# The first expert pair's gate products split around the second half of its gather, with the side products stored from ScalarE's queue and the eighth weight tile loaded sooner

### What is the reference?

```python
def expert_choice_moe(h, w_router, w_gate_e, w_up_e, w_down_e):
    b, s, _ = h.shape                                   # 1, 512
    cap = EC_CAPACITY * s // N_EXPERTS                  # 64 tokens of each of 16 experts
    affinity = jax.nn.softmax((h @ w_router).astype(jnp.float32), axis=-1)
    top_aff, idx = lax.top_k(jnp.swapaxes(affinity, 1, 2), cap)
    bidx = jnp.arange(b)[:, None, None]
    xe = h[bidx, idx]
    hid = jax.nn.silu(jnp.einsum('becd,edf->becf', xe, w_gate_e)) * jnp.einsum('becd,edf->becf', xe, w_up_e)
    ye = jnp.einsum('becf,efd->becd', hid, w_down_e)
    return jnp.zeros_like(h).at[bidx, idx].add(ye * top_aff[..., None].astype(ye.dtype))

for i in range(DEPTH):                                  # DEPTH = 2
    ...
    x = x + expert_choice_moe(rms_norm(x, g_moe[i]), w_router[i], w_exp_gate[i], w_exp_up[i], w_exp_down[i])
    ple_gate = jax.nn.sigmoid(rms_norm(x, g_ple[i]) @ w_ple_gate[i])
    x = x + ple_gate * (p[i] @ w_ple[i])                # p[i] @ w_ple[i]: the side products
```

### Which lines change?

It has five parts. The side products are kept where xs will lie, each is stored from ScalarE's own DMA queue right after the next has been copied, and ScalarE's writing of a half of xs waits for the four stores that read that half's place. Tile 8 is issued as soon as the side input has been split into its high and low parts, ahead of tiles 9 and 10, and no longer after all stores. The second half of the first pair's gather moves from ahead of that pair's gate products to between their two parts. TensorE gets short filler products (128x128 by 128x128, result not used) at three places: 7 after the transposes of x, 5 after the transposes of the slots, 5 after the first half of the gather.

```diff
+def keep_clock(pe, v, bank, n):
+
+    for _ in range(n):
+        pe.matmul(bank[:, 0:P], v.ident[:], v.ident[:], start=True, stop=True)
...
-        self.stored, self.loaded = v.sig("ple_product_stored"), v.sig("ple_product_loaded")
-        self.all_summed, self.all_copied, self.all_stored = self.summed.ge(KT), self.copied.ge(KT), self.stored.ge(16 * KT)
+        self.stored, self.loaded = [v.sig(f"ple_product_stored{i}") for i in range(2)], v.sig("ple_product_loaded")
+        self.all_summed, self.all_copied, self.half_stored = self.summed.ge(KT), self.copied.ge(KT), [s.ge(16 * TB) for s in self.stored]
...
-        self.kept = v.nc.alloc_sbuf_tensor_at(v.name("ple_products_kept"), [P, KT, S], F32, offset=v.ring_base)
+        kept = v.nc.alloc_sbuf_tensor_at(v.name("ple_products_kept"), [P, TB, 2, S], F32, offset=v.layer_base + 64 * 1024)
+        self.kept = [kept[:, kt % TB, kt // TB, :] for kt in range(KT)]
...
-        act.activation(self.kept[:, kt, :], self.banks[kt][:], ACT.Copy).then_inc(*self.copied.inc())
-
-    def store(self, sp):
-        for kt in range(KT):
-            sp.wait_ge(*self.copied.ge(kt + 1))
-            sp.dma_start(self.out[:, kt * S:(kt + 1) * S], self.kept[:, kt, :]).then_inc(*self.stored.dma())
+        act.activation(self.kept[kt], self.banks[kt][:], ACT.Copy).then_inc(*self.copied.inc())
+
+    def store(self, act, kt):
+        act.wait_ge(*self.copied.ge(kt + 1))
+        act.dma_start(self.out[:, kt * S:(kt + 1) * S], self.kept[kt]).then_inc(*self.stored[kt // TB].dma())
...
             sp.wait_ge(*loads.mixer_products)
             loads.issue(sp, loads.APART)
-            products.store(sp)
+            sp.wait_ge(*v.ring.lo_ready(products.p))
+            loads.issue(sp, 8)
             sp.wait_ge(*products.all_summed)
             for g in (9, 10):
                 loads.issue(sp, g)
-            sp.wait_ge(*products.all_stored)
-            loads.issue(sp, 8)
...
             for kt in range(KT):
                 products.keep(act, kt)
+                if kt:
+                    products.store(act, kt - 1)
+            products.store(act, KT - 1)
             act.wait_ge(*norm.rstd.ge(1))
             for n in range(8):
                 h, tb = divmod(n, TB)
                 act.wait_ge(*x_turned.ge(n + 1))
+                if tb == 0:
+                    act.wait_ge(*products.half_stored[h])
                 act.activation(in_blocks(xs[:, tb, h * S:(h + 1) * S]), apart(x_bank(n)), ACT.Copy, scale=v.rstd[:, tb:tb + 1]).then_inc(*xs_ready.inc())
...
             for n in range(8):
                 turn(n)
+            pe.wait_ge(*t_copied.ge(1))
+            keep_clock(pe, v, v.ps[5], 7)
             pe.wait_ge(*slots.ge(1))
             for tb in range(TB):
                 last = pe.transpose(v.ps[4][:, tb * NE:(tb + 1) * NE], chosen[:, tb * P:(tb + 1) * P], v.ident[0:NE, 0:NE])
             last.then_inc(*slots_turned.inc())
+            keep_clock(pe, v, v.ps[5], 5)
...
             tensor_weights(pe, i, 0, 0, xe, gates)
             if i >= 1:
                 tensor_scatter(pe, i - 1, range(0, 4))
+            else:
+                tensor_gather(pe, 0, 1)
             tensor_pick_scatter(pe, i)
             pe.wait_ge(*at(xe_taken, i, 2))
             tensor_weights(pe, i, 0, 1, xe, gates)
...
             tensor_router(pe)
-            for q in range(2):
-                tensor_gather(pe, 0, q)
+            tensor_gather(pe, 0, 0)
+            keep_clock(pe, v, v.ps[5], 5)
             for i in range(NP):
                 tensor_pair(pe, i)
```

More of the change, by code:

```diff
@@ L2354, in keep @@
         act.wait_ge(*self.summed.ge(kt + 1))
-        act.activation(self.kept[:, kt, :], self.banks[kt][:], ACT.Copy).then_inc(*self.copied.inc())
-    def store(self, sp):
-        for kt in range(KT):
-            sp.wait_ge(*self.copied.ge(kt + 1))
-            sp.dma_start(self.out[:, kt * S:(kt + 1) * S], self.kept[:, kt, :]).then_inc(*self.stored.dma())
+        act.activation(self.kept[kt], self.banks[kt][:], ACT.Copy).then_inc(*self.copied.inc())
+    def store(self, act, kt):
+        act.wait_ge(*self.copied.ge(kt + 1))
+        act.dma_start(self.out[:, kt * S:(kt + 1) * S], self.kept[kt]).then_inc(*self.stored[kt // TB].dma())
     def load(self, sp, dst):
-        sp.wait_ge(*self.all_stored)
+        for half in self.half_stored:
+            sp.wait_ge(*half)
         sp.dma_start(dst[:], self.out.rearrange("p (k t) -> p k t", k=KT)).then_inc(*self.loaded.dma())
```

### What did one profiled run look like?

How to read it: one execution, slowest core, us unless ns; L and a number is a source line. 1 busy time by engine, 2 the same in 40 slices (tenths; PEclk the granted TensorE clock), 3 DMA queues, 4 the chain that set the end, 5 groups by cost and what they waited for, 6 DMA issues and landing times.

```text
span 3271.6 us, 40558 instructions
## 1 busy us (share of the span) xinstructions
PE 3224.2 (99%) x16642; PEld 2307.8 (71%) x16642; DVE 1709.6 (52%) x2646; ACT 1154.5 (35%) x1803; POOL 78.8 (2%) x78
## 2 busy tenths in 40 slices
PE   8999999999999999999999999999999999999998
PEld 6778886444448778886444438777888888888887
DVE  4775742212137775653222237447666676686665
ACT  5653322000025654323010125455333355452323
POOL 0000000000000000000000000111000010010000
PEclk9999999999999999999999999999999999999999
DMA  6122268999984112268999992321322222223231
GB/s 201 47 65 81 81 249 349 427 426 427 427 353 133 60 57 80 81 251 319 419 427 427 427 396 84 117 78 54 105 99 97 97 91 65 78 90 103 91 103 65
DMA packets 277078, 623.97 MB, mean 191 GB/s; under 512 B 11216, under 2 KB 208624, under 8 KB 228000
## 3 DMA queue, kind: packets, MB, share of 16 engines
q1 hardware_dynamic: 276368, 621.06, 50.1%
q10 hardware_dynamic: 528, 0.32, 0.0%
HBM read 612.93 MB, written 8.42 MB: 190 GB/s over the span
## 4 chain that ended last, share of the span: by engine, by line
PE 89%; DVE 6%; ACT 2%; DMA 2%; issue 1%; POOL 0%; POOLq 0%; DVEq 0%; SPq 0%; ACTq 0%
PE bank L2696 19%; PE bank L546 17%; PE bank L548 16%; PE bank L547 16%; PE bank L2681 4%; DMA expert_w<-in_w_exp_down 2%; PE bank L1729 1%; DVE w_lo L208 1%; PE bank L2736 1%; PE bank L1693 1%; PE bank L2737 1%; PE bank L3114 1%; PE bank L3164 1%; PE bank L3187 1%; ACT w_hi L200 1%
## 5 line engine op out<-in xcount | busy, mean ns | idle before, releaser
L546 PE MATMUL bank<-h_hi,w_hi 128*128 128x512 f32 x1648 | 653.0, 396 | 2.0 <-DVE w_lo L208 1.8
L548 PE MATMUL bank<-h_hi,w_lo 128*128 128x512 f32 x1648 | 642.4, 390 | 0.0
L547 PE MATMUL bank<-h_lo,w_hi 128*128 128x512 f32 x1648 | 641.8, 389 | 0.0
L208 DVE TENSOR_TENSOR w_lo<-w_raw,w_hi 128x2048 fp32r<-128x2048 f32 (+3 forms) x209 | 423.9, 2028 | 141.5 <-ACT w_hi L200 140.7
L2696 PE MATMUL bank<-expert_w,gathered 128*64 128x512 f32 x2016 | 443.5, 594 | 5.2 <-DMA expert_w<-in_w_exp_up 5.2
L200 ACT ACTIVATE w_hi<-w_raw 128x2048 fp32r<-128x2048 f32 (+3 forms) x209 | 355.8, 1702 | 236.8 <-PE bank L548 200.2
L546 PEld LDWEIGHTS bank<-h_hi,w_hi 128*128 128x128 f32 x1648 | 309.5, 188 | 80.1 <-issue 13.4
L548 PEld LDWEIGHTS bank<-h_hi,w_lo 128*128 128x128 f32 x1648 | 309.3, 188 | 65.9
L547 PEld LDWEIGHTS bank<-h_lo,w_hi 128*128 128x128 f32 x1648 | 309.7, 188 | 63.5 <-issue 1.9
L2696 PEld LDWEIGHTS bank<-expert_w,gathered 128*64 128x64 f32 x2016 | 141.4, 137 | 285.2 <-issue 268.2
L2696 PE MATMUL bank<-expert_w,hidden_t 128*64 128x512 f32 x1024 | 224.1, 594 | 4.7 <-DMA expert_w<-in_w_exp_down 4.7
(11 more groups left out here) (488 smaller groups left out, 4773.2 us busy)
## 6 DMA issues: line engine op xcount, KB each, us to landing
expert_w<-in_w_exp_up SPq DMA_DIRECT2D x64, 2048.0 KB, 23.7
expert_w<-in_w_exp_gate SPq DMA_DIRECT2D x62, 2048.0 KB, 24.3
expert_w<-in_w_exp_down SPq DMA_DIRECT2D x62, 2048.0 KB, 25.5
w_raw<-in_ffn_w_up SPq DMA_DIRECT2D x44, 1024.0 KB, 4.9
w_raw<-in_w_branch_gate SPq DMA_DIRECT2D x64, 512.0 KB, 3.7
w_raw<-in_ffn_w_down SPq DMA_DIRECT2D x22, 1024.0 KB, 4.8
w_raw<-in_w_in SPq DMA_DIRECT2D x20, 1024.0 KB, 5.1
w_raw<-in_hgrn_w_in SPq DMA_DIRECT2D x16, 1024.0 KB, 5.1
```

The costliest lines, as they stand in the source:

```text
L208: dve.tensor_tensor(self.w_lo[n % 2][:, 0:e], self.raw[n % self.RAW][:, 0:e], self.w_hi[n % 2][:, 0:e].bitcast(F32), ALU.subtract).then_in ...
L546: pe.matmul(out, st[0], mv[0], start=(j == 0), stop=False)
L547: pe.matmul(out, st[0], mv[1], start=False, stop=False)
L548: last = pe.matmul(out, st[1], mv[0], start=False, stop=(j == len(g.steps) - 1))
```

### How fast was the old version?

| what | us |
|---|---|
| measured time, median of 3 runs (lowest, highest) | 3275.19 (3274.32, 3279.27) |
| the profiled execution, its own time | 3273.68 |
| span of its profile | 3271.6 |
| TensorE busy in it | 3224.2 (99%) |
| mean granted clock of TensorE | 0.996 of full speed |
| HBM traffic over the span | 190 GB/s on average, 427 GB/s in the best slices |

### Faster or slower?

Change in run time: +0.64%.

| what | before | changed |
|---|---|---|
| measured time, median (lowest, highest), us | 3275.6 (3274.32, 3279.27) | 3298.68 (3292.39, 3300.88) |
| span of the profile, us | 3271.6 | 3290.4 |

The change makes the kernel slower: ratio 1.0064, 95% interval 1.0052 to 1.0077. The profile after is of the fastest of its four executions (3292.39 us), so it shows 18.8 of the 23 us between the medians.

The account below looks back on a forecast made before the run. Expert stages were taken as bound by DMA, their end moving with TensorE's path to tile 8. Split waits +4.2, clock -1.6 and stores +0.4 gave +3.0 us, so 3278.2 us; predicted 3278 us, range 3271 to 3285.

Parts of the forecast that it names:

- the term for the stores: Stores on a queue beside the tile loads may hold up xs by some tenths: +0.4 us in the sum.
- strongest way to a slower kernel: ScalarE copies the gathered first half only after the second four stores and xs; gate products 3 us later per layer, 3284.5 us.
- the fillers into waits: TensorE's filler products go into waits, with no cost in the sum; they may keep the second layer's gather clock.
- TensorE's first use of tile 8: Expert stage's end moves with this use, as DMA engines last run dry near 568 us, the next load waiting for it.
- its earlier load off the path: Tile 8 arriving sooner lies off TensorE's path, since the DMA gap at 568 us swallows it; no term in the sum.
- The split's own waits: Gate products wait for ScalarE's copies (1.14 us), selection transposes for VectorE's weighing (0.76), each plus about 0.1: +2.1 us per layer.
- 1.6 us returned by the clock: Second layer's gather took 9.04 us against 7.41 in the first; if fillers keep the clock, about 1.6 us return.

### Why was the prediction wrong?

**The main cause of the measured slowdown** is the delay of the side products' stores by weight tiles that are in flight with them. Each store was moved to ScalarE's queue, where tiles 9 and 10 (2 MB each, on SyncE's queue) run beside it and no longer behind it, and tile 8, the first of the pair's down tiles, was issued ahead of all stores. ScalarE, which works in order, waits for the stores before it can write xs (what the gather reads) and then copy the gathered tokens that the first gate products need. The stores' median time to land rose from 2.4 to 9.4 us in the first layer, the longest from 4.3 to 17.4, and the gate products began at 534.8 and not 527.6 us. With tiles 9 and 10 held back until the last store had landed, and nothing else altered, the slowdown fell from 0.64% (0.52 to 0.77) to 0.24% (0.14 to 0.33); with the stores put on SyncE's queue between tiles 8 and 9 it fell to 0.23% (0.14 to 0.33). With only ScalarE's order altered, so that it copies the gathered half ahead of the wait for the last four stores, it fell to 0.33% (0.22 to 0.44).

**The step that failed** is the term for the stores. The prediction put them at +0.4 us in the sum and called them some tenths; no row stood behind that figure. The split and the fillers alone, on the kernel before, measured 0.07% (-0.02 to 0.17), so about 0.57%, some 19 us, belongs to the stores with the early tile 8. The prediction did name one of the two waits, as its strongest way to a slower kernel (the copy of the gathered half stands behind the second four stores), but gave it 3 us per layer and a low chance (its 3284.5 us is 3284.2 by its own terms). It measured 7.5 us in the first layer and 0.1 in the second. In the first layer the gather started 3.6 us later than before; the gate products then started 6.1 us later than the end of the gathered half allowed, and ran their first part at a granted clock of 0.50 to 0.54, because TensorE had stood idle for 6.3 us: 8.46 us in place of the 7.09 that they took after a split gather without this wait.

**How the DMA engines shared.** Two queues did not add bandwidth: from 516 to 528 us the rate was 378 to 427 GB/s with stores and tile loads in flight, no more than the 427 GB/s of tile loads alone, and 0.25 MB stores took up to 17.4 us between the tiles' packets. By the Trainium skill, page DMA: Bandwidth & Descriptors, section Issuing engines are not separate DMA queues, transfers started by different engines run on the same 16 DMA engines and interleave, and a second issuer saves only the time to issue. This trace agrees: its two queues reached no higher rate, and a store's issue took some 0.33 us on either engine.

The 2.4 us of the kernel before were not a property of SyncE's queue either. Its last load ahead of the stores had landed by 508.4 us, tiles 9 and 10 stood behind them, and tile 8 was issued at 517.5 us: the DMA engines moved only 131 to 235 GB/s from 509 to 517 us. In the changed kernel tile 8 was issued at 499.1 us and landed at 516.0, tiles 9 and 10 followed at 513 to 514, and the rate was 302 to 428 GB/s from 509 to 519 us. Stores on SyncE's queue behind this early tile 8 took 7.6 us by the median and 10.5 at most, stores on ScalarE's with tiles 9 and 10 held back 6.2 and 8.6.

**The wait for the first four stores** was not in the prediction at all. The last transposes of x need banks that are free only when the first writes of xs have been made, and these now wait for the fourth store (518.0 us in the changed kernel). The router's slot transposes started at 522.1 and not at 518.7 us in the first layer, and in the second 4.2 us after VectorE had finished, which is most of the 5.6 us lost there. In the profiled execution it costs about as much (7.7 us over both layers) as the other wait with its clock (7.6). The prediction put the fillers into waits at no cost; here seven of them lay on the path behind the late transposes, 1.56 and 1.99 of these 7.7 us.

This wait is what remains when the other is cured. With the stores on SyncE's queue behind tile 8, and with tiles 9 and 10 held back, the kernel is still 0.23% and 0.24% slower, against the 0.07% of the split and the fillers alone: some 5 us. In these two kernels the slot transposes are still 7.6 and 3.8 us late over both layers, of which the seven fillers ahead of them take 4.4 and 3.1 us. No run took away the first wait by itself, and none issued tile 8 late with the stores at their new place, so the share of the early tile 8 is read from the traces and not measured.

**What the prediction had right.** It took the end of each expert stage to move with TensorE's first use of tile 8, in the first down products, since the DMA engines run dry there. In the first layer of the kernel before, the changed one and its six variants the last 32 products began 386.5 to 386.8 us after the first down products, though these began anywhere from 564.1 to 579.2 us. For the same reason the tile loaded sooner returned nothing: the DMA engines stood still later, from 531 to 538 us. But the prediction also called its earlier load off the path, and there it was in flight ahead of the stores that ScalarE waits for. The split's own waits were costed rightly, at 2.1 us per layer with 1.6 us returned by the clock in the second, +2.6 us in all: with the split and fillers alone the stretch from the gather to the down products grew by 2.27 and 0.65 us. The fillers' purpose was real as well: without them the second layer's gather half took 6.08 us in place of 3.64. The changed kernel without them measured 0.57% (0.36 to 0.77), which can't be told from 0.64%, so whether they gain or cost time as a whole is not shown.

### What carries over to other kernels?

Before a small store is given a queue of its own, ask what large loads will be in flight beside it and who waits for it; if an engine on the critical path does, put the store ahead of the loads in their own queue, or issue the loads after it. A load that is moved ahead of such a store counts as well. When a buffer is moved to free one place, look for the waits at the new place: here the wait moved from the load of tile 8, which had some 30 us of slack (issued at 517.5 us, landed within 15.8, first used at 564.1), to ScalarE, on whose in-order queue the next matmuls' operand hung. In a stage bound by DMA, find the last moment at which the DMA engines run dry and follow what releases the next load; idle DMA time ahead of it is worth nothing.

### What did the runs show of the hardware that was not expected?

A 256 KB store beside 2 MB loads on another queue took 7.8 to 17.4 us to land, and it varied: the longest of the first layer took 17.4 us in the changed kernel's profile and 11.5 in that of a kernel whose code is the same up to the gather. With fewer tile loads beside them the same stores took 4.5 to 8.6 us, and on the loads' own queue, behind a 2 MB load, 6.0 to 10.5, against 2.0 to 4.3 where the last load ahead of them had landed by 508.4 us and the next were issued behind them. Filler products of 128x128 by 128x128 in float32 took 1.56 us for seven, some 0.22 us each.
